# Attention of a hybrid MLA block: a head's value products, 12 of 512 columns in one place or 24 of 256 in three turns

## The edit

A head's value products are made in one piece, over all 512 queries and 6 key tiles (12 products of 512 columns), in the first turn of the next head between its scores and its transposes; the last head's follow the last turn. Before, the two halves of the queries were made apart, in groups of 6 products of 256 columns: the first half in the fourth turn and the next head's first turn, the second half in the next head's first and second turns. The semaphore `pv_ps` now counts heads, and the waits on it follow.

```diff
@@ SyncE
-            sp.wait_ge(s("pv_ps"), 2 * HEADS)
+            sp.wait_ge(s("pv_ps"), HEADS)
@@ ScalarE
             def output_part(h):
-                act.wait_ge(s("pv_ps"), 2 * h + 2)
+                act.wait_ge(s("pv_ps"), h + 1)
...
                 act.wait_ge(s("t_ps0"), g + 1)
-                wait(act, s("pv_ps"), g // 2 - 1)
+                wait(act, s("pv_ps"), h)
@@ TensorE
-            def output(h, half, part):
-                pe.wait_ge(s("pt_lo"), TT * h + 2 * half + 2)
+            def output(h):
+                pe.wait_ge(s("pt_lo"), TT * (h + 1))
                 wait(pe, s("o_val"), h)
-                q = slice(half * 2 * P, (half + 1) * 2 * P)
-                for kt in range(3 * part, 3 * part + 3):
+                for kt in range(KT):
                     for n, p_ in enumerate((pthi, ptlo)):
-                        last = pe.matmul(ps[:, 6, q], vs[:, kt, h, :], p_[:, kt, q], start=kt == 0 and n == 0,
+                        last = pe.matmul(ps[:, 6, :], vs[:, kt, h, :], p_[:, kt, :], start=kt == 0 and n == 0,
                                          stop=kt == KT - 1 and n == 1)
-                if part == 1:
-                    last.then_inc(s("pv_ps"), 1)
+                last.then_inc(s("pv_ps"), 1)
...
                 if g + 2 < HEADS * TT:
                     scores(g + 2)
-                if t == 3:
-                    output(h, 0, 0)
                 if t == 0 and h >= 1:
-                    output(h - 1, 0, 1)
+                    output(h - 1)
                 transposes(g)
-                if t == 0 and h >= 1:
-                    output(h - 1, 1, 0)
-                if t == 1 and h >= 1:
-                    output(h - 1, 1, 1)
                 if g > 0:
                     conv_piece(*CONV_TURNS[g])
-            output(HEADS - 1, 0, 1)
-            for part in range(2):
-                output(HEADS - 1, 1, part)
+            output(HEADS - 1)
```

## What the kernel has to compute

```python
def mla_attend(q_nope, q_rope, k_nope, k_rope, v):
    scale = (QK_NOPE_DIM + QK_ROPE_DIM) ** -0.5
    s = (jnp.einsum('bqhd,bkhd->bhqk', q_nope, k_nope)
         + jnp.einsum('bqhr,bkr->bhqk', q_rope, k_rope))
    pr = jax.nn.softmax(s.astype(jnp.float32) * scale, axis=-1).astype(v.dtype)
    return jnp.einsum('bhqk,bkhd->bqhd', pr, v)
```

## Where the time went without the edit

| | |
|---|---|
| median of 3 runs | 836.86 us (834.83 to 837.34) |
| the profiled execution, its time / its span | 835.77 / 833.8 us |
| granted TensorE clock, mean | 0.989 |
| TensorE matmul busy | 809.0 us (97%) |
| VectorE / ScalarE / GpSimd busy | 465.5 / 373.7 / 377.2 us |
| chain that ended last, share of TensorE | 92% |
| of it, value products (L1822) / transposes (L1811) / convolution pieces (L1715) | 3% / 2% / 8% |

### Profiler output for the unedited kernel

One profiled execution on the slowest core, in us unless ns is written; L12 is line 12 of the kernel. 1 busy time (PEld: TensorE's weight loads), 2 busy tenths in 40 slices (PEclk: granted clock), 3 DMA queues, 4 the chain that ended last, 5 costly groups with the idle time before them and its releaser, 6 DMA issues.

```text
span 833.8 us, 11438 instructions
## 1 busy us (share of the span) xinstructions
PE 809.0 (97%) x3937; PEld 674.1 (81%) x3937; DVE 465.5 (56%) x635; ACT 373.7 (45%) x592; POOL 377.2 (45%) x197
## 2 busy tenths in 40 slices
PE   4899999999999999999999999999999999999996
PEld 3778877888888888888788988888888888888884
DVE  5778687688898377878204575555555555000005
ACT  7656556565666322323324664443344443122125
POOL 5315484526433544654534064444444444443434
PEclk9899999999999999999999999999999999999998
DMA  9752342102110788786263034333333332223212
GB/s 303 219 172 51 77 102 51 51 26 52 26 51 27 240 263 254 227 245 209 89 239 101 1 107 120 101 94 88 94 101 101 101 99 85 93 101 101 87 40 102
DMA packets 120289, 97.82 MB, mean 117 GB/s; under 512 B 13660, under 2 KB 106105, under 8 KB 120249
## 3 DMA queue, kind: packets, MB, share of 16 engines
q1 hardware_dynamic: 120137, 97.26, 38.0%
q10 hardware_dynamic: 112, 0.04, 0.0%
HBM read 95.17 MB, written 2.10 MB: 117 GB/s over the span
## 4 chain that ended last, share of the span: by engine, by line
PE 92%; DVE 3%; ACT 2%; DMA 1%; issue 1%; POOL 1%; POOLq 0%; SPq 0%; DVEq 0%; ACTq 0%
PE ps L422 25%; PE ps L424 25%; PE ps L423 25%; PE ps L1715 8%; PE ps L1822 3%; PE ps L1811 2%; PE ps L1575 1%; DMA xt<-x_dram 1%; ACT work L747 1%; PE ps L1907 0%; DVE x L1510 0%; ACT work L1063 0%; PE ps L1889 0%; PE ps L1858 0%; DVE ps L1508 0%
## 5 line engine op out<-in xcount | busy, mean ns | idle before, releaser
L341 POOL TENSOR_TENSOR wlo<-raw,whi 128x1024 fp32r<-128x1024 f32 (+4 forms) x125 | 280.4, 2251 | 362.0 <-ACT whi L333 361.6
L422 PE MATMUL ps<-hhi,whi 128*128 128x512 f32 (+1 forms) x520 | 196.0, 377 | 0.2 <-DVE hlo L1457 0.2
L424 PE MATMUL ps<-hhi,wlo 128*128 128x512 f32 (+1 forms) x520 | 195.6, 376 | 0.0
L423 PE MATMUL ps<-hlo,whi 128*128 128x512 f32 (+1 forms) x520 | 195.5, 376 | 0.0
L333 ACT ACTIVATE whi<-raw 128x1024 fp32r<-128x1024 f32 (+4 forms) x125 | 118.3, 958 | 130.7 <-PE ps L424 77.4
L422 PEld LDWEIGHTS ps<-hhi,whi 128*128 128x128 f32 x520 | 97.8, 188 | 18.1 <-DVE hlo L1457 0.4
L423 PEld LDWEIGHTS ps<-hlo,whi 128*128 128x128 f32 x520 | 97.9, 188 | 18.0
L424 PEld LDWEIGHTS ps<-hhi,wlo 128*128 128x128 f32 x520 | 97.8, 188 | 17.9
L1485 DVE SCALAR_TENSOR_TENSOR work<-ps,prm,work 128x511 f32<-128x511 f32 x44 | 33.0, 750 | 75.0 <-ACT work L1039 73.9
L1390 DVE SCALAR_TENSOR_TENSOR adacc<-ada,cvec,adacc 128x1024 f32<-128x1024 f32 x28 | 63.6, 2307 | 14.7 <-DMA ada<-w_ada_dram 14.7
L422 PE MATMUL ps<-whi,fhi 128*128 128x512 f32 x176 | 69.7, 396 | 0.0
(11 more groups left out here) (290 smaller groups left out, 1519.7 us busy)
## 6 DMA issues: line engine op xcount, KB each, us to landing
raw<-w_up_dram SPq DMA_DIRECT2D x88, 256.0 KB, 3.1
ada<-w_ada_dram SPq DMA_DIRECT2D x32, 512.0 KB, 6.2
raw<-w_in_dram SPq DMA_DIRECT2D x56, 256.0 KB, 4.4
raw<-w_down_dram SPq DMA_DIRECT2D x44, 256.0 KB, 2.7
adaraw<-w_ada_dram SPq DMA_DIRECT2D x32, 256.0 KB, 5.6
raw<-w_o_dram SPq DMA_DIRECT2D x16, 256.0 KB, 3.0
xt<-x_dram SPq DMA_DIRECT2D x4, 512.0 KB, 8.1
raw<-w_attn_out_dram SPq DMA_DIRECT2D x8, 256.0 KB, 2.7
```

The source lines that it names most:

```text
L341: ins = (engine or nc.gpsimd).tensor_tensor(out=l, in0=r, in1=h.bitcast(F32), op=ALU.subtract)
L422: pe.matmul(o, l[0], r[0], start=start, stop=False)
L423: pe.matmul(o, l[0], r[1], start=False, stop=False)
L424: return pe.matmul(o, l[1], r[0], start=False, stop=stop)
```

## Measured

Run time went up by 1.1%.

The changed kernel takes 845.23 us (median of 6 runs, 843.44 to 845.66) against 836.26 us of the kernel before on the same chip: ratio 1.011, 95% interval 1.0097 to 1.0122, 9.0 us slower.

A forecast was written before the change was run, and what follows sets the result against it. TensorE was taken to bound the attention stage, its waits there reaching the kernel's end. Waits of 2.0 + 0.7 + 0.7 + 0.3 less 0.6 saved made 3.1 us longer: 840.0 us, 8 in 10 between 836.6 and 843.0.

The forecast's parts named there:

- The saving by products of 512 columns in place of twice 256: Value products of all 8 heads on TensorE: twelve wide ones take less than 24 narrow, saving 0.3 to 0.8 us, say 0.6.
- Waits for the last low part (`ptlo`) of a head's probabilities at the seven hand-overs: First products after each hand-over: TensorE waits 1.1 us at the third, 0.9 at the sixth, 0.5 to 1 at the other five.
- The last head's own wait: Last head's products, after the last turn: they wait some 0.3 us for their own low part.
- The emptied second turn: Last head: without 0.7 us of filling products, TensorE's wait for the low part grows from 0.43 to about 1.1 us.
- The failing step: Hand-overs and second turn: TensorE comes 0.7 us earlier relative to VectorE's chain, whose low-part finish times come from the old trace.
- The prediction's case for no loss: Hand-overs: VectorE's long scalings fell there by chance and vanish with shifted times, leaving 836.9 us; within 0.3% got chance 0.35.

## Afterwards

### Why the prediction was wrong: VectorE's chain was taken as fixed

The main cause: with all of a head's value products in one place, TensorE's turns become uneven, and in the short ones it waits for VectorE, which has the same work to do in every turn. Shown by taking part of that work away: with VectorE's scaling of the probabilities left out of both kernels, the new order costs 1.9 us against the old one (836.59 against 834.66), with it 9.0 us. The scaling is at times held, that is, takes up to 2.1 us in place of 0.62 while a GpSimd operation runs beside it; how much of the 9.0 us is this hold and how much the plain work was not separated.

The prediction said 840.0 us (836.6 to 843.0), 3.1 us slower; measured were 845.23 against 836.26 us. The direction was right, the size a third of the true one. Its terms are judged here by the distances between TensorE's starts in the two profiled executions. The stage is the distance from the first transposes of the attention stage to the first product of the merge, 135.1 us before the change and 143.8 after it.

- **The saving by products of 512 columns in place of twice 256, put at 0.6 us: right.** With 24 narrow products in the new place the stage took 144.6 us, with 12 wide ones 143.8, 0.75 us less. The whole times, 845.07 and 845.23 us, don't show it, and don't show a cost of width either.
- **Waits for the last low part (`ptlo`) of a head's probabilities at the seven hand-overs from one head to the next, put at 2.7 us: nearly right.** For the third and the sixth the prediction read 1.1 and 0.9 us off the old trace; the profile of the changed kernel gives 1.22 and 0.75. For the other five it took 0.7 us without a row behind it; they came to 0.7, of which 0.57 at the fifth alone, and that this fits is luck. The seven together came to 3.0 us, counted as the distance between the last score's start and the first product's, less the 0.23 us that it takes in a full stream. The last head's own wait, put at 0.3 us, was 0.3.
- **The emptied second turn, put at 0.7 us: half of what it cost.** Six products that stood there before filled TensorE's time ahead of its next transposes. The last head's third transposes alone lost 1.4 us, from 0.6 to 2.0 us of distance beyond the full stream. TensorE came 0.7 us earlier there, as forecast. But VectorE's low part was also finished 0.7 us later, counted from the transposes before: VectorE had stood still for 1.93 us in the long first turn, then had two convolution taps and the maxima to do, and its scaling took 1.49 us in place of 1.15.
- **What the sum put at nothing: all other places where TensorE needs another engine.** Transposes behind scores lost 1.4 us more in all, and convolution pieces behind transposes, which need products and gates that VectorE makes after the low part, 1.9 us more. Scores lost 0.4 us to ScalarE.

The failing step is the one that moved TensorE's arrival by 0.7 us at two kinds of place, took VectorE's finish from the old trace and asked about no other place. The places that it had, less the saving, come to 4.0 us in place of 3.1; those that it lacked are 3.7 us.

The losses add up: 3.0 + 0.3 + 1.4 + 1.4 + 1.9 + 0.4 = 8.4 us, less 0.75 us for the width 7.7. To the 8.7 by which the stage grew 1.0 us is missing. Part of it are the first distances after a wait, each 0.1 us longer than in a full stream; the rest was not traced one by one.

Why VectorE couldn't follow. From a head's fourth transposes to the next head's first, TensorE took 3.8 to 4.3 us before the change and takes 6.3 to 7.4 after it; the turns behind are down from 3.8 to 4.3 us to 3.1 to 3.6 where nothing is waited for and no keys are made. In the long turn VectorE has done its maxima and scaling and then stands still until the tile is transposed: its waits for the copied tile grew from 1.6 to 13.2 us. In the short turns it needs 2.8 us for maxima, scaling and low parts when the scaling is plain, but 4.2 us when it is held (199.81 to 204.00 us), besides the convolution's work, against 3.56 us of TensorE. What it loses in the long turn it can't make up. This is the same work of VectorE, less evenly asked for: its busy share stayed at 56%, which warns of nothing.

The scaling was held for longer, too: the 32 scalings sum to 28.5 us before and 33.0 us after, though the work is the same. In the changed kernel with only 128 of 768 columns scaled, 841.60 us, each scaling is 0.33 us shorter but the held one still takes up to 1.8 us; the stage went from 143.8 to 140.5 us. Leaving the scaling out brought 136.2. So a little less than half of what the scaling costs came back by its columns, and the rest only when its held forms and the last 0.29 us of each were gone too.

What doesn't go through VectorE's own time. Without scaling the stage is still 2.2 us longer in the new order. There one convolution piece waits for its gate as long as with scaling (0.6 us), because VectorE itself waits for ScalarE ahead of that gate, and scores lose the same 0.4 us to ScalarE.

Which part of the move did it. With narrow products and no product waiting for the last low part (12 ahead of the transposes, 12 behind), the stage was 3.8 us longer than before and the kernel 2.3 us slower, by the ratio of the runs' times; with six products left in the fourth turn and 18 ahead of the transposes, 4.1 and 3.3 us. Only with all 24 ahead and all waiting for the last tile it was 9.4 and 9.5 us. The parts don't add up. That would fit a second engine that is nearly full in the short turns, where each change alone uses up some of its room and only what goes beyond the room is waited for; no run shows it.

The prediction's case for no loss, that VectorE's long scalings would fall elsewhere with shifted times, failed: at the third and sixth hand-over they took 2.02 us each where they had taken 1.78 and 2.03. Nine scalings fell beside GpSimd's split of the convolution's weights in either kernel, but after the change six of them began 0.2 to 0.7 us earlier in its 2.4 us: the nine took 11.6 us before and 15.0 us after. That is 3.4 of the 4.5 us by which all scalings grew.

### What to carry to other kernels

Products used as filler can be worth more than their own time: here they kept the turns even for the engine that works behind, and moving 0.7 us of them out of two turns of each head, and all of a head's products ahead of the next transposes, cost 9 us. Before gathering them, compare each turn's length with what the next engine needs in that turn, its longest form and all of its side work included, and follow every consumer of that engine, not only the one that the moved work waits for. A gain of under 1 us by a better shape is not worth an order that leaves a second engine without work in one turn and short of time in three.

### What the runs showed of the hardware

- VectorE's scaling from SBUF to SBUF waited for GpSimd's weight split. Plain it takes 0.62 us (768 columns) or 0.29 us (128). Each of the nine scalings that began while GpSimd's weight split (2.4 us) ran ended 0.41 to 0.42 us after it, before the change (189.17 against 188.76) and after it (188.61 against 188.19); with 128 columns it was 0.08 to 0.09 us (189.89 against 189.81). The time behind the release goes with the columns, the time ahead of it with GpSimd's operation. The low-part subtractions of 512 columns, with one input in PSUM, kept their 0.67 to 0.70 us in all runs, also beside a running GpSimd operation (188.53 to 189.21, inside one from 188.28 to 190.60).
- One kind of GpSimd operation held it less: beside the scaled copy of a key tile (64x768, 2.1 to 2.3 us), in the kernels before and after the change, the scalings that began in its first 1.0 us ended 0.7 or 0.9 us before that operation did, in each of the two kernels one of them in its plain 0.62 us (246.47 to 247.09, inside 245.59 to 247.77). Those that began 1.3 us into it ended 0.4 us after it like the others. No run asks why.
- The Trainium skill, "SBUF — State Buffer", section "Who interferes with whom", calls the port pair that VectorE and GpSimd share an exclusive lock, held for the whole instruction, and counts `tensor_scalar` among the operations that can enter a two-port mode and then take it, while an operation of VectorE with one SBUF input outside the two-port modes doesn't. The pairs of end times with the weight split agree with that, and so do the subtractions; the scaling that took its plain 0.62 us inside GpSimd's key copy doesn't, as far as the recorded span of that copy can be trusted.
- 12 products of 512 columns at 0.23 us apart and 24 of 256 at 0.12 take nearly the same time; a stationary tile loaded once for 512 columns instead of twice for 256 saved 0.75 us in 96 product pairs.
